# Earlier spread of conditioning vectors, and head sums of squares as two short-format passes, in a four-layer fp32 block

### What is the reference?

```python
def rms(x, g):
    x32 = x.astype(jnp.float32)
    y = x32 * lax.rsqrt(jnp.mean(x32 * x32, axis=-1, keepdims=True) + EPS)
    return (y * g.astype(jnp.float32)).astype(x.dtype)
...
    c_act = jax.nn.silu(c)
    for l in range(DEPTH):
        ada = c_act @ w_ada[l] + b_ada[l]
        sh1, sc1, gt1, sh2, sc2, gt2 = [a[:, None, :] for a in jnp.split(ada, 6, axis=-1)]
        h = rms(x, g_mix[l]) * (1.0 + sc1) + sh1
        ...
        qa = axial_rope_2(rms(qa, q_norm_a[l]), row_cs, col_cs)
        ka = axial_rope_2(rms(ka, k_norm_a[l]), row_cs, col_cs)
        ...
            qs.append(apply_rope_2(rms(qb, q_norm_b[l, g]), *seq_cs))
            kss.append(apply_rope_2(rms(kb, k_norm_b[l, g]), *seq_cs))
        ...
        x = x + gt2 * (jnp.square(jax.nn.relu(h2 @ w_ff1[l])) @ w_ff2[l])
```

### What was edited?

The conditioning vectors are loaded by the first DMA of the SyncE queue, ahead of the modulation tiles, with a semaphore of their own; ScalarE's start waits for them alone and no longer for `ident` and `gfin`, and TensorE waits for those two ahead of its sixth tile, VectorE after its first stage. The spread of rows 0 and 1 into `crow` is issued once the first modulation is done, that of row 2 in layer 1's attention, instead of at the start of the two MLPs. In layers 2 and 3 ScalarE writes the squares twice, once in fp32 and once in fp32r (`sq_hi`); GpSimd subtracts to give the remainder (`sq_lo`, in a part of `crow`), ahead of its cosine product; TensorE sums both with an fp32r matrix of ones and waits for the remainder. The core of the diff:

```diff
+        blk = sb("blk", [P, P], F32R)
+        sq_hi = sb("sq_hi", [P, 2, S], F32R)
...
+        sq_lo = crow[:, 1, :].bitcast(F32R).rearrange("p (a b) -> p a b", b=S)
...
+            sp.dma_start(small[:, 0:64], io["cv"]).then_inc(cv_in, 16)
             for ti in range(MOD_EARLY):
...
                 for ti in range(MOD_EARLY):
+                    if ti == 5:
+
+                        pe.wait_ge(const_in["start"], 32)
                     if ti % 4 == 0:
...
-            def bank_rope(slot, sq):
-
-                pair_read(slot)
+            def bank_rope(i):
+
+                pe.wait_ge(sq_split, t.next(sq_split))
                 take_pair(2)
-                pe.matmul(bank(2), b_blk, sq, start=True, stop=True).then_inc(job_act, 1)
+                pe.matmul(bank(2), blk[:], sq_hi[:, i % 2, :], start=True, stop=False)
+                pe.matmul(bank(2), blk[:], sq_lo[:, i % 2, :], start=False, stop=True).then_inc(job_act, 1)
...
                 act.dma_start(prm[:], io["prm"][0]).then_inc(const_in["prm"], 16)
-                act.wait_ge(const_in["start"], 48)
+                act.wait_ge(cv_in, 16)
...
+            def spread_conditioning(slot, row):
+                act.dma_start(crow[:, slot, :], io["crow"][row:row + 1].to_broadcast([P, D])).then_inc(crow_in, 16)
+
             def late_rows():

                 act.wait_ge(mod_used, MOD_FIRST + 18)
                 fourier_constants()
+
+                act.wait_ge(crow_out, 32)
+                spread_conditioning(0, 0)
+                spread_conditioning(1, 1)
...
-                    if layer < 2:
-
-                        act.wait_ge(crow_out, 32)
-                        for v in range(2 - layer):
-                            act.dma_start(crow[:, v, :], io["crow"][2 * layer + v:2 * layer + v + 1].to_broadcast([P, D]))\
-                               .then_inc(crow_in, 16)
...
+                if layer == 1:
+
+                    act.wait_ge(mod_folded, t.now(mod_folded, MOD_RING))
+                    spread_conditioning(0, 2)
...
-            def rope_scaled(slot, col, qg, sq):
+            def rope_scaled(i, slot, col, qg, sq):

                 act.wait_ge(rope_done, t.next(rope_done))
                 act.activation(qg, bank(slot), ACT.Copy, scale=prm[:, col:col + 1]).then_inc(rope_gained, 1)
-                act.activation(sq, bank(slot), ACT.Square).then_inc(pair_free[slot], 1)
+                act.activation(sq, bank(slot), ACT.Square)
+                finish(act.activation(sq_hi[:, i % 2, :], bank(slot), ACT.Square), pair_free[slot], sq_high)
...
-                    act.activation(g_sq[i], late_y[i], ACT.Square, bias=bias[:, i, 0:1]).then_inc(pair_free[i], 1)
+                    act.activation(g_sq[i], late_y[i], ACT.Square, bias=bias[:, i, 0:1])
+                    finish(act.activation(sq_hi[:, i, :], late_y[i], ACT.Square, bias=bias[:, i, 0:1]),
+                           pair_free[i], sq_high)
...
-            act.dma_start(small[:, 0:64], io["cv"]).then_inc(const_in["start"], 16)
             act.dma_start(ident[:], io["ident"]).then_inc(const_in["start"], 16)
             act.dma_start(gfin[:], io["gfin"]).then_inc(const_in["start"], 16)
...
-            dve.wait_ge(const_in["start"], 48)
             barrier()
             first_mod()
+            dve.wait_ge(const_in["start"], 32)
...
-            def rope_cos(part, qg, qc):
+            def rope_parts(part, qg, qc, sq):
                 for i in part:
+
+                    pool.wait_ge(sq_high, t.next(sq_high))
+                    pool.tensor_tensor(sq_lo[:, i % 2, :], sq[i % 2], sq_hi[:, i % 2, :].bitcast(F32), ALU.subtract)\
+                        .then_inc(sq_split, 1)
                     pool.wait_ge(rope_gained, t.next(rope_gained))
```

More of the change, by code:

```diff
@@ L169, in program @@
         mod_used = sem("mod_used")
+        cv_in = sem("conditioning_in")
         cact_done = sem("cact_done")
@@ L189, in program @@
         rope_done = sem("rope_done")
+        sq_high = sem("square_high_part")
+        sq_split = sem("square_split")
         rope_gained = sem("rope_gained")
@@ L1167, in gqa @@
                     if k == 5:
-                        bank_rope(0, g_sq[0])
+                        bank_rope(0)
                     h_wait(k)
@@ L1173, in gqa @@
                 mm.then_inc(job_act, 1)
-                bank_rope(1, g_sq[1])
+                bank_rope(1)
                 bank_product(w, P, 256, 1, tile_used)
-                bank_rope(3, g_sq[0])
+                bank_rope(2)
                 t.next(rope_done)
@@ L1181, in gqa @@
                 bank_product(w, 0, 256, 0, job_act)
-                bank_rope(1, g_sq[1])
+                bank_rope(3)
                 maxima(0, late)
@@ L1185, in gqa @@
                 maxima(1, early)
-                bank_rope(0, g_sq[0])
+                bank_rope(4)
                 by_feature(w, range(4, KC)).then_inc(tile_used, 1)
@@ L1323, in dilated @@
                                 bank_product(w, 0, 256, 0, job_act)
-                        bank_rope(i % 2, r_sq[i % 2])
+                        bank_rope(i)
                     if pr == 0:
@@ L1924, in scaled @@
                     job(last=last)
-                    rope_scaled(slot, PQA, g_qg[i % 2], g_sq[i % 2])
+                    rope_scaled(i, slot, PQA, g_qg[i % 2], g_sq[i % 2])
                 def by_feature():
@@ L1985, in project @@
                     job(last=i % 2 == 1)
-                    rope_scaled(i % 2, PQB + i, r_qg[i % 2], r_sq[i % 2])
+                    rope_scaled(i, i % 2, PQB + i, r_qg[i % 2], r_sq[i % 2])
                 def placed(g, c, heads):
@@ L3032, in _ @@
             pool.memset(eps[:], EPS)
+            blk32 = blk[:].bitcast(F32)
+            pool.memset(blk32, 0.0).then_inc(own_pool, 1)
+            pool.wait_ge(own_pool, t.next(own_pool))
+            for r in (slice(0, 64), slice(64, P)):
+                pool.memset(blk32[r, r], 1.0)
             barrier()
@@ L3048, in _ @@
                 pool.memset(g_va[1][:, :, 0:64], 1.0)
-                rope_cos(range(5), g_qg, g_qc)
+                rope_parts(range(5), g_qg, g_qc, g_sq)
                 pool.wait_ge(const_in["dilated"], t.next("dilated", 16))
-                rope_cos(range(2), r_qg, r_qc)
+                rope_parts(range(2), r_qg, r_qc, r_sq)
                 pool.wait_ge(st_free, t.next(st_free, 4) + 2)
                 pool.memset(d_v[:, :, :, 64:128], 1.0)
-                rope_cos(range(2, 12), r_qg, r_qc)
+                rope_parts(range(2, 12), r_qg, r_qc, r_sq)
                 add_squares(S)
```

### What does the profiler show before the change?

The page is one execution under the profiler, slowest core; times in us unless marked ns, Lnnn a source line. Parts: engine busy times, 40 slices in busy tenths (PEclk is TensorE's granted clock), DMA queues, the critical chain, the costliest instruction groups (busy, mean ns, idle before and its releaser), DMA issues.

```text
span 3528.8 us, 43371 instructions
## 1 busy us (share of the span) xinstructions
PE 3398.1 (96%) x16732; PEld 2687.1 (76%) x16732; DVE 2019.2 (57%) x2502; ACT 1232.1 (35%) x1530; POOL 353.3 (10%) x334
## 2 busy tenths in 40 slices
PE   7999998999999999989998999999999999999999
PEld 3777767888888776678886477878888477878887
DVE  5556657654556566565557566365557666355443
ACT  1335535212213345342225333343224433333222
POOL 0000101101102001011113011001112011001000
PEclk9999999999999999999999999999999999999999
DMA  8221102332232122034442122225443122222223
GB/s 335 77 79 67 64 0 85 108 131 96 106 119 89 58 78 85 12 126 179 172 171 79 36 97 71 91 98 201 166 166 127 59 85 78 84 96 96 95 95 107
DMA packets 59868, 367.48 MB, mean 104 GB/s; under 512 B 8840, under 2 KB 9480, under 8 KB 18640
## 3 DMA queue, kind: packets, MB, share of 16 engines
q1 hardware_dynamic: 42384, 265.84, 21.4%
q10 hardware_dynamic: 17344, 99.71, 7.7%
HBM read 354.27 MB, written 2.33 MB: 101 GB/s over the span
## 4 chain that ended last, share of the span: by engine, by line
PE 81%; DVE 10%; ACT 4%; issue 3%; DMA 1%; ACTq 0%; DVEq 0%; POOL 0%; SPq 0%; POOLq 0%
PE pair L599 49%; PE pair L1086 8%; PE pair L766 5%; PE pair L667 2%; PE pair L637 2%; PE pair L1154 2%; PE pair L705 2%; PE pair L922 1%; PE pair L611 1%; DVE w_lo L2179 1%; PE pair L1008 1%; ACT w_hi L1447 1%; PE pair L983 1%; DVE mxg L2758 1%; PE pair L1285 1%
## 5 line engine op out<-in xcount | busy, mean ns | idle before, releaser
L2179 DVE TENSOR_TENSOR w_lo<-raw,w_hi 128x2048 fp32r<-128x2048 f32 x221 | 506.9, 2293 | 285.8 <-ACT w_hi L1447 280.1
L1447 ACT ACTIVATE w_hi<-raw 128x2048 fp32r<-128x2048 f32 x221 | 421.6, 1908 | 629.2 <-PE pair L599 531.4
L599 PE MATMUL pair<-h_hi,w_hi 128*128 128x512 f32 (+2 forms) x1856 | 598.6, 365 | 20.8 <-DVEq L2171 15.1
L599 PE MATMUL pair<-h_lo,w_hi 128*128 128x512 f32 (+2 forms) x1856 | 599.7, 365 | 0.0
L599 PE MATMUL pair<-h_hi,w_lo 128*128 128x512 f32 (+2 forms) x1856 | 596.6, 363 | 0.0
L599 PE MATMUL pair<-u_hi,w_hi 128*128 128x512 f32 (+3 forms) x1152 | 385.0, 370 | 13.5 <-DVE x L2220 4.9
L599 PE MATMUL pair<-u_lo,w_hi 128*128 128x512 f32 (+3 forms) x1152 | 385.1, 370 | 0.0
L599 PE MATMUL pair<-u_hi,w_lo 128*128 128x512 f32 (+3 forms) x1152 | 382.6, 368 | 0.0
L599 PEld LDWEIGHTS pair<-h_hi,w_hi 128*128 128x128 f32 (+2 forms) x1856 | 309.9, 184 | 84.8 <-DVEq L2171 15.8
L599 PEld LDWEIGHTS pair<-h_hi,w_lo 128*128 128x128 f32 (+2 forms) x1856 | 311.5, 184 | 64.0
L599 PEld LDWEIGHTS pair<-h_lo,w_hi 128*128 128x128 f32 (+2 forms) x1856 | 310.8, 184 | 61.3
(11 more groups left out here) (373 smaller groups left out, 4889.8 us busy)
## 6 DMA issues: line engine op xcount, KB each, us to landing
raw<-in_wt_dram SPq DMA_DIRECT2D x222, 1024.0 KB, 4.8
arena<-in_modw_dram ACTq DMA_DIRECT2D x78, 1024.0 KB, 5.2
arena<-in_modw_dram SPq DMA_DIRECT2D x18, 1024.0 KB, 7.3
arena<-arena SPq DMA_DIRECT2D x136, 64.0 KB, 2.0
arena<-negm_rows_dram ACTq DMA_DIRECT2D x16, 384.0 KB, 4.1
x<-in_xt_dram SPq DMA_DIRECT2D x1, 3072.0 KB, 16.3
arena<-in_fconst_dram ACTq DMA_DIRECT2D x2, 1414.0 KB, 6.7
arena<-in_brope_dram ACTq DMA_DIRECT2D x4, 640.0 KB, 3.7
```

The lines of the kernel that those rows point to most:

```text
L599: mm = pe.matmul(pp[p][0:m, lo:hi], a[0:rows, k * width + c0:k * width + c0 + m], b[0:rows, k, lo:hi], start=(k == 0 and i == 0), stop=(k ...
L1447: act.activation(w_hi[slot][:], raw[slot][:], ACT.Copy).then_inc(w_hi_done, 1)
L2179: dve.tensor_tensor(w_lo[slot][:], raw[slot][:], w_hi[slot][:].bitcast(F32), ALU.subtract)\
```

### How long did it take before?

| what | value |
|---|---|
| median of 3 runs | 3530.62 us (3519.81 to 3534.14) |
| the profiled execution: its time, its span | 3530.54 us, 3528.8 us |
| TensorE (PE) busy | 3398.1 us, 96% |
| VectorE (DVE) busy | 2019.2 us, 57% |
| ScalarE (ACT) busy | 1232.1 us, 35% |
| GpSimd (POOL) busy | 353.3 us, 10% |
| L1094 on PE, the product of `bank_rope` | 68 records (two for each of 34 products), 591 ns median |
| L1638, the spreads of `crow` | 3, of 9.8 to 10.9 us from issue to landing |
| L3029 on POOL, the cosine products | 34, of 1270 to 2675 ns, median 1792 |

### Faster or slower?

Change in run time: +0.46%.

The changed kernel takes 3538.03 us (median of 18 runs, 3529.18 to 3552.98), the kernel before 3522.31 us in the same comparison. The ratio is 1.0046, with a 95% interval of 1.0033 to 1.0059: slower by about 16 us (0.0046 of 3522). So the traces serve to find where time moved, and the ratios to say how much.

What follows compares the result with a forecast made beforehand. TensorE, busy 96% of the span, was taken as the bound. Terms: 15 us (MLP waits), 5 us (start) and 8 us (sums, 14 less 6 given back), 28 us in all, so about 3502 us, range 3487 to 3519 us.

Steps and rivals of the forecast that it cites:

- The early spread of the vectors: MLPs of layers 0 and 1: early vectors let VectorE go on before TensorE runs out, removing both waits, 15 us.
- the early start: Kernel start: vectors first in their queue start ScalarE 8 us earlier; 5 us counted, as TensorE later waits for a modulation tile.
- the waits of 7.7 and 7.4 us: MLPs of layers 0 and 1: TensorE stands until VectorE, waiting 11.3 us for the vectors' spread, releases a pair.
- The shorter product: The 34 sums of squares: two fp32r passes take 0.62 us against 1.02 us for one fp32 product, 14 us less.
- the step that failed first: Whole kernel: TensorE is busy 96% of the span, so only shortening its work or its waits can move the end.
- The additions, the second square and the subtraction: Ahead of the sums: later twelve per layer hidden by a 5.5 us projection, first five give back 3 us a layer, 6 us.
- The sentence on how no gain could come: Slowed subtractions and ScalarE's queue add 0.8 us before 34 products, 27 us; conversion and transfers take the rest; 3531 us.

### Why was the prediction wrong?

The forecast was 3502 us, 28 us less than before; the kernel took 3538.03 us, 16 us more.

The main cause of the measured outcome: the remainder's subtraction on GpSimd cost about 27 us, mostly by shutting VectorE's rotary operations out while GpSimd read, and the second square on ScalarE about 14 us. Together they ate the 23 us that the earlier load and spread of the vectors won, and 18 us more. With the earlier vectors alone, and the sums as before, the kernel took 3500.99 us, 0.9935 of the time before; with the whole change 1.0046. Three kernels that sum the high part twice, so that TensorE never waits for the remainder, show the parts: with the subtraction still made 3540.37 us; without it 3513.13 us; without the fp32 square too 3498.00 us.

Of the 35 us by which the attention of layers 2 and 3 is longer in the trace of the whole change than in that of the last of these, 12.4 us are TensorE's own work, the same products at a granted clock of 0.95 and 0.96 in place of 0.97 (more of it at 1.2 GHz); the rest is waiting.

The Trainium skill, page "SBUF — State Buffer", section "Who interferes with whom", says that a VectorE instruction with two inputs in SBUF contends with a GpSimd instruction that reads SBUF, by an exclusive lock, and not with one that only writes. The trace agrees in form: VectorE's operations of 0.69 us ended 0.55 us after GpSimd's, at 1.66 to 1.78 us. A fill in place of the subtraction brought VectorE's 170 rotary operations from 150.9 us in all down to 135.3 us, those over 1.5 us from 32 to 10, and the time from 1.0047 to 0.9990 of that before.

Point by point:

- The early spread of the vectors was counted at 15 us and the early start at 5 us. The sum was right: the kernel with these alone gained 23 us (17 to 29 us by the interval of its ratio, 0.9918 to 0.9952). That the two terms add up so well is in part luck. In the traces the weight conversions jumped ahead by 11.3 and 10.2 us at the two MLPs, more than the waits of 7.7 and 7.4 us that I counted; behind the first of these waits TensorE's pairs of products started 0.64 us apart and not 0.35 us, at a granted clock of 0.51 (1.2 GHz, 606 to 613 us in the trace of before). The start gave 0 to 5 us, depending on the execution, as TensorE then waits 14.4 to 16.7 us for modulation tiles. Another 8 us or so in layer 0's MLP, 0.3 us at each tile, separate the trace of before from all the others; the cause stays open.
- The shorter product was counted at 14 us. Its size was right, 0.4 us a sum, and its place wrong: the step that failed first is that, at 96% busy, TensorE's work is what moves the end. In the attention of layers 2 and 3 TensorE stands at the end of a group of sums until VectorE has done its rotary operations and what stands behind them. With the shorter product and the earlier vectors, and no other addition, the time from one sum of squares to the next shrank from 6.35 to 5.95 us, TensorE's wait for VectorE behind the group grew from 2.27 and 0.98 to 4.16 us, and the time stayed (0.9931 against 0.9935). In the traces, TensorE is busy 8.5 us less in the attention of the two layers (635.4 to 626.9 us), which is no shorter for it (668 and 672 us). TensorE's share of 96% is an average over stages with other limits.
- The additions, the second square and the subtraction, were counted at 6 us, as delays of the remainder that a projection of 5.5 us mostly hides. This step failed with the largest error. They cost 41 us (0.0040 + 0.0076, times 3522). I asked only whether the remainder reaches TensorE in time, and the run in which TensorE does not wait for it shows that this cost nothing (1.0047 against 1.0046). I did not ask what the longer work does to ScalarE and VectorE, which pace each other: ScalarE scales the next projection only when VectorE has ended an earlier turn, and makes the root for VectorE after it.
- The trace of before showed GpSimd's cosine product at 2.67 us, and I read it as a latency. It was the sign of the lock: the same shape takes 1.3 us where it is alone, and VectorE's operation of 0.69 us beside one of the long ones takes 1.78 us. A second operation of this kind on GpSimd brought VectorE's operations over 1.2 us from 13 to 34.
- The sentence on how no gain could come named the subtractions "slowed beside VectorE" and ScalarE's longer queue, with 3531 us; it had the right engines, and the direction of the main effect reversed. It is VectorE that was slowed beside GpSimd. Its 27 us, from 0.8 us of waiting before each of 34 products, agree with the subtraction's measured 27 us by luck: TensorE waited only 8.2 us for the subtraction in layer 2's attention, and without that wait nothing was won.

What stays open is how the 27 us of the subtraction divide. By the run with the cosine product first, 19 us come without any delay of that product; by the run with the fill, 20 us go when GpSimd does not read. Both leave about 7 us for the delay, but the fill was 0.35 us shorter than the subtraction, and the order with the cosine product first has two more kinds of waits on ScalarE. How much of the second square's 14 us is the longer path through ScalarE and how much the lower clock behind it is open, too.

### What carries over to other kernels?

Before moving an elementwise step to an idle GpSimd, look at the timeline for what VectorE does at that moment. Where VectorE's operations with two inputs in SBUF run beside it and end a stage, GpSimd's "free" time is paid for by VectorE: here 34 subtractions of 1.3 us cost 27 us. A shorter product on the busiest engine, 14 us by its rows, brought nothing that could be measured in a stage where that engine already waits for another one at the end, so read the waits of the stage and not the share of the span. A total can mislead as well: TensorE's busy time fell by the 14 us that were meant, but in other stages. And take such a change apart when it has two independent halves: one of these won 23 us by itself.

### What did the runs show of the hardware?

A result that nobody reads can cost as much as one that is waited for: GpSimd's subtraction, with TensorE not waiting for it, took the kernel from 0.9971 to 1.0047 of the time before. A fill of 1024 elements a partition on GpSimd takes 0.954 us, less than its subtraction of 512 elements (1.30 us). One fp32 product of 128x128 by 128x512 held TensorE 0.4 us longer than two fp32r passes (6.35 and 5.95 us from one sum to the next, at the full clock). TensorE's granted clock fell during waits of some us: it was 1.00 ahead of a wait of 4.16 us and 0.51 in the 10 us around and behind its end, where the score products started 0.21 us apart and not 0.11 us.
